# A two-block transformer layer on one core: the second MLP in four quarters, its down product in Strassen's form

## The chip, the cores and the metric

The kernel runs on 1 core of one Trainium2 chip. Times are device microseconds of one execution, the median of the runs shown.

## What is computed

The reference runs two transformer blocks over 512 tokens of width 1024, batch 1. Only the MLP of the second block is touched; all weights are float32.

```python
D_MODEL = 1024; SEQ = 512; D_FF_2 = 4 * D_MODEL
u = rmsnorm_2(x, norm_mlp_g[i]) @ w_up[i]                    # 512 x 1024 by 1024 x 4096
x = x + jnp.square(jax.nn.relu(u)) @ w_down[i]               # 512 x 4096 by 4096 x 1024
gate = jax.nn.sigmoid(rmsnorm_2(x, norm_ple_g[i]) @ w_ple_gate[i])
x = x + gate * (p[i].astype(x.dtype) @ w_ple_proj[i])
```

## The kernel before

Activations lie with features on the 128 partitions and the 512 tokens as columns: `xt` holds x in 8 chunks of 512 columns. A float32 product is made of three matmuls of a rounded type (fp32r). Each operand is split into a high part, its rounded value, and a low part, the remainder; `mm3` (line 648) issues high x high, high x low and low x high into one PSUM bank. For activations the parts are `h_hi` and `h_lo`, or halves of `big_r`; for weights `w_hi` and `w_lo`.

Weights come in panels of 128 x 2048 by SP's DMA into the two halves of `ring` (`loads`, line 604). Half a panel at a time, ScalarE casts them into `w_hi` (`hi`, line 1363, its copy is L1370) and POOL subtracts to `w_lo` (`low`, line 2800, its subtraction is L2807, 1024 columns). TensorE waits for POOL's count (`weights_here`), SP loads the next panel when both remainders are made. Each engine runs its own queue in the order written; engines meet only through semaphores.

The second MLP is made in two halves of 2048 hidden features, one after the other, up, down, up, down (lines 1322 to 1325). An up tile is 128 hidden features by 512 tokens, 8 steps of k, so 24 matmuls of 512 columns into bank 0 or 1 in turn; there are 16 in a half. `mlp_hidden` (line 2688) evacuates a tile on VectorE (relu times the row of inverse norms, L2694), ScalarE squares it twice (`squared_relu`, line 1941: once as it is, L1947, once rounded, L1949) and VectorE makes the remainder (L2697). A down tile is 128 features of x by 512 tokens with 16 steps of k, so 48 matmuls of 512 columns, 8 tiles in a half (`product_down`, line 743); `residual` (line 2036, L2043) adds it to `xt`. The last half's tiles go through `gained` (lines 2064 and 1430, `add_chunk` line 2045): besides the addition (L2052) ScalarE makes the chunk's high part times the next norm's gain (L1438) and its square (L1441), VectorE the low part (L2054) and the sum of squares (L2062), so that the gate product after it (`product_gained`, line 686) can start chunk by chunk. `token_sums` turns the sum of squares into the norm of each token.

## Time and profile before

| | |
|---|---|
| median of 3 runs | 1816.78 us (1816.75 to 1818.1) |
| span of the profiled execution | 1814.4 us |
| TensorE (PE) busy | 1786.4 us, 98% |
| VectorE (DVE) busy | 940.3 us, 52% |
| ScalarE (ACT) busy | 766.5 us, 42% |
| GpSimd (POOL) busy | 888.6 us, 49% |
| the MLP with its norm, from the first up tile | about 1411 to 1756 us of the span |

The profile is that of one execution. PE is TensorE's matmuls, PEld its weight loads, which overlap them; a matmul's record is longer than the distance to the next one, so a pace is read from starts. A line such as L639 or L2807 is that of a helper and stands for many places. "Idle before" in brackets at a row's end is how long the engine had nothing to do and what ended it. The granted clock is TensorE's, as a share of 2.4 GHz.

### The profile page before, as it was taken

The page shows a single profiled execution, that of the slowest core. Times are in us where ns is not written, and L with a number is a line of the kernel's source. Part 1 is how long each engine was busy: PE and PEld are TensorE (multiplying, and loading weights), DVE is VectorE, ACT ScalarE, POOL GpSimd, SP SyncE. Part 2 cuts the span into 40 slices and gives each one's busy share as a digit, 9 for nine tenths or more (in the row PEclk, how much of TensorE's full clock was granted, in tenths as well). Part 3 has the DMA queues.
Part 4 walks back from the last instruction along what each step waited for, and adds up shares of the span by engine and source line. Part 5 has one row for each costly group of instructions (what it writes and reads, how often), then busy time and mean ns, then how long its engine had stood idle before and what let it go on. Part 6 is the DMA issues. An engine that isn't in the chain of part 4 may idle for free.

```text
span 1814.4 us, 24188 instructions
## 1 busy us (share of the span) xinstructions
PE 1786.4 (98%) x8802; PEld 1479.8 (82%) x8802; DVE 940.3 (52%) x1316; ACT 766.5 (42%) x1395; POOL 888.6 (49%) x675
## 2 busy tenths in 40 slices
PE   8999999999999999999999999999999999999998
PEld 7887878888888888888877888887888888888886
DVE  7259997525568832875773211358665220022437
ACT  5357887444433322224345422378233432133223
POOL 5246866474444444444442654449544444444442
PEclk9999999999999999999999999999999999999999
DMA  5420000351123233234322122211232232222321
GB/s 197 140 93 24 25 1 24 101 178 70 60 89 107 92 116 116 96 112 139 103 83 70 47 93 92 93 47 57 77 107 98 83 103 92 93 93 96 113 92 47
DMA packets 24846, 161.51 MB, mean 89 GB/s; under 512 B 3008, under 2 KB 3520, under 8 KB 5952
## 3 DMA queue, kind: packets, MB, share of 16 engines
q1 hardware_dynamic: 24480, 158.89, 25.4%
q10 hardware_dynamic: 288, 1.57, 0.2%
q8 instruction: 50, 0.82, 0.2%
q14 instruction: 28, 0.23, 0.0%
HBM read 158.36 MB, written 2.10 MB: 88 GB/s over the span
## 4 chain that ended last, share of the span: by engine, by line
PE 92%; ACT 3%; DVE 3%; issue 1%; POOL 1%; DMA 0%; SPq 0%; DVEq 0%; ACTq 0%
PE psum L639 90%; PE psum L913 2%; DVE h_lo L2265 1%; ACT q_st L1645 1%; DVE negmax L2272 1%; ACT h_hi L1658 0%; ACT spare_r L1896 0%; ACT tmp L1886 0%; ACT q_st L1886 0%; DMA xt<-in_x 0%; DVE big L2759 0%; PE psum L1251 0%; POOL q_st L2851 0%; PE psum L1145 0%; DVE o_acc L2293 0%
## 5 line engine op out<-in xcount | busy, mean ns | idle before, releaser
L2807 POOL TENSOR_TENSOR w_lo<-ring,w_hi_r 128x1024 fp32r<-128x1024 f32 (+2 forms) x260 | 624.2, 2422 | 716.8 <-ACT w_hi_r L1370 716.8
L639 PE MATMUL psum<-h_hi,w_hi_r 128*128 128x512 f32 (+1 forms) x1208 | 469.6, 390 | 2.0 <-ACT h_hi L1516 0.8
L639 PE MATMUL psum<-big_r,w_hi_r 128*128 128x512 f32 (+1 forms) x1568 | 467.3, 381 | 0.9 <-DVE xt L2052 0.5
L639 PE MATMUL psum<-h_lo,w_hi_r 128*128 128x512 f32 (+1 forms) x1208 | 466.8, 388 | 0.0
L639 PE MATMUL psum<-h_hi,w_lo 128*128 128x512 f32 (+1 forms) x1208 | 466.6, 388 | 0.0
L1370 ACT CAST w_hi_r<-ring 128x1024 fp32r<-128x1024 f32 x286 | 284.2, 1042 | 346.7 <-PE psum L639 338.3
L639 PEld LDWEIGHTS psum<-big_r,w_hi_r 128*128 128x128 f32 x1568 | 289.9, 188 | 57.6 <-issue 1.4
L639 PE MATMUL psum<-big_r,w_lo 128*128 128x512 f32 (+1 forms) x784 | 298.3, 380 | 0.0
L639 PEld LDWEIGHTS psum<-h_hi,w_hi_r 128*128 128x128 f32 x1208 | 226.9, 188 | 51.3 <-issue 3.3
L639 PEld LDWEIGHTS psum<-h_hi,w_lo 128*128 128x128 f32 x1208 | 226.8, 188 | 46.5
L639 PEld LDWEIGHTS psum<-h_lo,w_hi_r 128*128 128x128 f32 x1208 | 226.9, 188 | 46.4 <-DVE h_lo L2152 0.5
L639 PEld LDWEIGHTS psum<-big_r,w_lo 128*128 128x128 f32 x784 | 147.4, 188 | 28.2
L2851 POOL TENSOR_SCALAR q_st<-q_st,coef,side 128x31 f32<-128x31 f32 (+4 forms) x192 | 101.4, 544 | 41.8 <-DVE coef L2286 41.1
L2043 DVE TENSOR_TENSOR xt<-psum,xt 128x512 f32 x16 | 11.1, 692 | 134.2 <-PE psum L639 134.2
L1728 ACT ACTIVATE o_acc<-tmp 128x512 f32<-128x512 f32 x22 | 13.9, 632 | 156.3 <-DVE tmp L2097 156.3
L2815 POOL TENSOR_TENSOR w_lo<-ring,w_hi_r 128x1024 fp32r<-128x1024 f32 (+1 forms) x24 | 54.8, 2305 | 45.2 <-ACT w_hi_r L1370 45.1
L1645 ACT ACTIVATE q_st<-psum,negmax 128x512 f32<-128x512 f32 (+3 forms) x128 | 67.1, 532 | 12.3 <-DVE negmax L2272 10.6
L913 PE MATMUL psum<-ident,q_st 128*128 128x128 f32 (+1 forms) x384 | 60.3, 276 | 6.4 <-DVE h_lo L2265 4.6
L639 PE MATMUL psum<-big_r 128*128 128x256 f32 (+3 forms) x288 | 65.2, 316 | 0.2 <-DVE q_st_r L2629 0.2
L2694 DVE SCALAR_TENSOR_TENSOR o_acc<-psum,rstd 128x512 f32<-128x512 f32 x32 | 22.1, 691 | 83.1 <-PE psum L639 83.1
L2097 DVE SCALAR_TENSOR_TENSOR tmp<-q_st,params,tmp 128x511 f32<-128x511 f32 (+2 forms) x68 | 61.3, 902 | 7.2 <-DVE tmp L2095 0.2
L1947 ACT ACTIVATE tmp<-o_acc 128x512 f32<-128x512 f32 x32 | 20.2, 632 | 103.1 <-DVE o_acc L2694 103.1
(362 smaller groups left out, 2463.4 us busy)
## 6 DMA issues: line engine op xcount, KB each, us to landing
ring<-in_panels SPq DMA_DIRECT2D x144, 1024.0 KB, 4.9
w_hi<-in_panels SPq DMA_DIRECT2D x2, 1024.0 KB, 4.8
out<-big SPq DMA_DIRECT2D x8, 256.0 KB, 2.4
ring<-in_panels SPq DMA_DIRECT2D x4, 256.0 KB, 7.0
xt<-in_x SPq DMA_DIRECT2D x4, 256.0 KB, 5.0
xt<-in_x SPq DMA_DIRECT2D x2, 512.0 KB, 8.0
big<-in_mem ACTq DMA_DIRECT2D x1, 1024.0 KB, 6.3
q_st<-in_ple ACTq DMA_DIRECT2D x1, 512.0 KB, 3.4
```

Source lines behind the costliest of these rows:

```text
L639: return nc.tensor.matmul(o, l, r, start=start, stop=stop, **kw)
L913: last = nc.tensor.transpose(psum[0:n, 4 + w % 2, c0:c0 + P], p[:, x * nk + k:x * nk + k + n], ident[:, :])
L1370: nc.scalar.copy(dst[:, p], ring[:, p]).then_inc(hi_done[j], 1)
L1645: last = nc.scalar.activation(p[:, cs], s_[:, cs], ACT.Exp, bias=small(negmax, part)[:, x:x + 1], accum_out=small(total, part)[:, x:x + 1])
L1947: nc.scalar.activation(tmp[:, b * S:(b + 1) * S], act_o[:, b * S:(b + 1) * S], ACT.Square) \
L2097: ins = V.scalar_tensor_tensor(out=o, in0=src, scalar=w, in1=o, op0=ALU.mult, op1=ALU.add)
L2265: V.tensor_tensor(nsa_block(1, part), psum[:, 4 + w % 2, 0:n].rearrange("p (k c) -> p k c", c=part["nh"] * P), plain(nsa_block(0, part)), ...
L2272: ins = V.tensor_reduce(small(negmax, part), s_, axis=AX_X, op=ALU.max, negate=True)
L2694: V.scalar_tensor_tensor(out=act_o[:, b * S:(b + 1) * S], in0=bank(b), scalar=0.0, in1=r_row[:, :], op0=ALU.max, op1=ALU.mult).then_inc(ev ...
L2807: g.tensor_tensor(w_lo[:, p], ring[:, p], plain(w_hi[:, p]), ALU.subtract) \
L2815: g.tensor_tensor(w_lo[:, p], ring[:, p], plain(w_hi[:, p]), ALU.subtract).then_inc(lo_done[j], 1)
L2851: last = g.tensor_scalar(p[:, cs], p[:, cs], small(coef, part)[:, x:x + 1], gates[:, 3 * head + part["br"]:3 * head + part["br"] + 1], ALU ...
```

## The change

The MLP is made in four quarters of 1024 hidden features. A quarter has 8 up tiles as before, then the down product of these 1024 features as two sets `j`, each for 4 chunks of x. In a set the weights are a 2 x 2 matrix of blocks (each two chunks of x by four steps of k), and the hidden features and tokens another; seven products of blocks take the place of eight (`M_PRODUCTS`: the weight block or sum, which of seven combinations of hidden blocks it meets, its bank, and whether it begins the bank or goes on in it). A product is 2 tiles x 4 steps of k x 3 matmuls of 256 columns, 24 in all.

What is added for that: VectorE makes the sums of hidden blocks after each pair of up tiles (`m_combine`) and splits all seven combinations with ScalarE (`m_hidden`); it makes four sums of weight blocks a set, 1024 columns each (`m_ahead`, written between its other steps), and after each product adds a bank into two half chunks of `xt` (`m_add`). Weights move in units of 1024 columns through four slots of `w_hi` and `w_lo`: ScalarE casts unit u + 4 when unit u is done (`m_next`), POOL makes the remainder of every unit (`M_DVE_LOW` is empty), SP loads blocks of 1024 columns. The sums of weights are written over raw blocks that are no longer wanted. The chunks of the next norm (`gate_chunk`, `gate_low`) are made during the last set, not after each tile.

The core of the diff; block offsets, home slots of the weights, the semaphores and the first two up tiles are left out.

```diff
+M_ORDER = (0, 4, 1, 5, 2, 6, 3, 7)
+M_PRODUCTS = (("L11", 0, 0, True), ("S1", 1, 2, True), ("S2", 4, 0, False), ("L12", 2, 1, True),
+              ("S3", 5, 0, False), ("S4", 3, 2, False), ("L22", 6, 0, False))
+M_ADDS = ((0, 0, 0), (1, 1, 2), (0, 1, 0), (0, 0, 1), (1, 1, 0), (0, 1, 2), (1, 0, 0))
+M_SUM = {"S1": 1, "S3": 2, "S2": 3, "S4": 4}
+SUB = 8 * P
+M_DVE_LOW = ()
...
+            for q in range(MQ):
+                before = mlp_down(q - 1, 1, 0)
+                for i in range(MUP):
+                    if i >= 4:
+                        m_low_wait(mlp_up(q, i - 4))
+                    elif q == 0:
+                        sp.wait_ge(lo_done[i // 2], 2 * (PAIR0["mix_out"] + 1) + 1 + i % 2)
+                    elif i < 2:
+                        m_low_wait(before + 1 + i)
+                        sp.wait_ge(m_sum, 4 * (2 * q - 1) + 3 + i)
+                    else:
+                        m_low_wait(before + 3 + i)
+                    m_load_up(q, i)
+                if q:
+                    m_low_wait(before + 4)
+                m_load_down(q, 0, "L11")
+                m_low_wait(mlp_up(q, 4))
+                m_load_down(q, 0, "L21")
+                m_low_wait(mlp_up(q, 5))
+                m_load_down(q, 0, "L22")
+                m_low_wait(mlp_up(q, 7))
+                m_load_down(q, 0, "L12")
+                m_low_wait(mlp_down(q, 0, 1))
+                sp.wait_ge(m_sum, 8 * q + M_SUM["S2"])
+                m_load_down(q, 1, "L11")
+                m_low_wait(mlp_down(q, 0, 2))
+                sp.wait_ge(m_sum, 8 * q + M_SUM["S4"])
+                m_load_down(q, 1, "L21")
+                m_low_wait(mlp_down(q, 0, 4))
+                m_load_down(q, 1, "L22")
+                m_low_wait(mlp_down(q, 0, 6))
+                m_load_down(q, 1, "L12")
...
+            pe.wait_ge(split_done, SPLIT0["mix"])
             product("mix_out", 2, lambda k: (chunk_r(8 + k), chunk_r(24 + k)))
-            product_gained("mlp_up_a", F2C // 8, "mlp2", lambda: token_sums(6, acc), lambda: spread_rows(5, r_tok))
-            product_down("mlp_down_a", HALF["mlp_a"], SPLIT0["mlp_a"])
-            product("mlp_up_b", F2C // 8, hk)
-            product_down("mlp_down_b", HALF["mlp_b"], SPLIT0["mlp_b"])
...
+            def m_weights(u):
+                pe.wait_ge(m_low[M_BY_DVE[u]], M_LOW[u])
+            def m_tile(u, b, k, first, last):
+                return mm3(bank(b), w(u % 4 * SUB + k * P), hk(k), first, last)
+            def m_product(q, j, p):
+                x, combo, b, begins = M_PRODUCTS[p]
+                m, u = 2 * q + j, mlp_down(q, j, p)
+                if p in (0, 1, 3) and m >= 2:
+                    pe.wait_ge(m_read, MSET * (m - 1))
+                elif p in (2, 4, 5, 6):
+                    pe.wait_ge(m_read, MSET * m + {2: 1, 4: 3, 5: 2, 6: 5}[p])
+                m_weights(u)
+                for n in range(2):
+                    for k in range(4):
+                        if n == 0 and j == 0:
+                            pe.wait_ge(m_comb_lo, 12 * q + 3 * k + (1 if p < 2 else 3))
+                        wk, rk = w(u % 4 * SUB + (4 * n + k) * P), m_operand(combo, k)
+                        o = psum[:, m_bank(q, j, b), n * 256:(n + 1) * 256]
+                        mm(o, wk[0], rk[0], begins and n == k == 0, False, skip_group_check=True)
+                        mm(o, wk[0], rk[1], False, False, skip_group_check=True)
+                        last = mm(o, wk[1], rk[0], False, n == 1 and k == 3, skip_group_check=True)
+                last.then_inc(m_done, 1)
...
+            for q in range(MQ):
+                for i in range(0 if q else 2, MUP):
+                    u = mlp_up(q, i)
+                    pe.wait_ge(m_relu, MUP * q + i - 1)
+                    m_weights(u)
+                    for k in range(KD):
+                        last = m_tile(u, i % 2, k, k == 0, k == KD - 1)
+                    last.then_inc(m_done, 1)
+                for j in range(2):
+                    for p in range(MSET):
+                        m_product(q, j, p)
+            pe.wait_ge(m_relu, MQ * MUP)
             product_gained("ple_g", 1, "ple2", lambda: token_sums(7, acc), lambda: spread_rows(6, r_tok))
             for n in range(4, KD - 1):
...
+            def m_cast(u):
+                key = m_key(u)
+                b = M_HOME[key]
+                if key[-1] in M_SUM:
+                    act.wait_ge(m_sum, 4 * (2 * key[0] + key[1]) + M_SUM[key[-1]])
+                else:
+                    act.wait_ge(m_full[b], M_FULL[key])
+                nc.scalar.copy(w_hi[:, m_slot(u)], m_raw(b)).then_inc(m_hi, 1)
             gain_of = lambda name: params[:, COL[name]:COL[name] + KD]
...
+            def m_next(u):
+                act.wait_ge(m_done, u + 1)
+                m_cast(u + 4)
+            def m_hidden(q, i):
+                n, k = MUP * q + i, i // 2
+                pair = 4 * q + k
+                act.wait_ge(m_relu, n + 1)
+                r = act_o[:, n % 2 * S:(n % 2 + 1) * S].rearrange("p (c t) -> p c t", t=256)
+                if i % 2 == 0:
+                    if pair >= 4:
+                        act.wait_ge(m_comb, 2 * (pair - 4) + 2)
+                    nc.scalar.activation(m_first(k)[:, 0:3:2, :], r, ACT.Square).then_inc(m_square, 1)
+                    m_next(mlp_up(q, i))
+                    act.wait_ge(m_comb, 2 * pair + 1)
+                    nc.scalar.copy(m_split(0, 0, 2, k), m_first(k)[:, 0:2, :]).then_inc(m_comb_hi, 1)
+                else:
+                    if pair >= 2:
+                        act.wait_ge(m_comb_lo, 3 * (pair - 2) + 2)
+                    nc.scalar.activation(m_second(k), r, ACT.Square).then_inc(m_square, 1)
+                    act.wait_ge(m_square, n + 1)
+                    nc.scalar.copy(m_split(0, 2, 2, k), m_second(k)).then_inc(m_comb_hi, 1)
+                    m_next(mlp_up(q, i))
+                    act.wait_ge(m_comb, 2 * pair + 2)
+                    nc.scalar.copy(m_split(0, 4, 3, k), m_turned).then_inc(m_comb_hi, 1)
...
+            def gate_chunk(n):
+                act.wait_ge(m_read, MSET * (2 * MQ - 1) + (0, 0, 0, 0, 6, 6, 7, 7)[n])
+                x = xt[:, n * S:(n + 1) * S]
+                nc.scalar.activation(h_hi[:, n * S:(n + 1) * S], x, ACT.Copy, scale=gain_of("ple2")[:, n:n + 1]) \
+                    .then_inc(gain_hi, 1)
+                act.wait_ge(squares, SQ0["ple2"] + n)
+                nc.scalar.activation(sqt[:, :], x, ACT.Square).then_inc(gain_sq, 1)
+            for q in range(MQ):
+                for i in range(MUP):
+                    m_hidden(q, i)
+                for j, p in itertools.product(range(2), range(MSET)):
+                    if (q, j) != (MQ - 1, 1):
+                        m_next(mlp_down(q, j, p))
+            last_set = mlp_down(MQ - 1, 1, 0)
+            for p in range(3):
+                m_next(last_set + p)
+                gate_chunk(p)
+            act.wait_ge(m_done, last_set + 4)
+            hi(PAIR0["ple_g"], 0, parts=(0,))
+            gate_chunk(3)
+            act.wait_ge(m_done, last_set + 5)
+            hi(PAIR0["ple_g"], 0, parts=(1,))
+            for n in range(4, KD):
+                gate_chunk(n)
+            act.wait_ge(m_done, last_set + MSET)
+            hi(PAIR0["ple_g"], 1)
             root(7, r_tok[:, :], bank(2, NT))
...
+            def m_evacuate(q, i):
+                n = MUP * q + i
+                dve.wait_ge(m_done, mlp_up(q, i) + 1)
+                if n >= 2:
+                    dve.wait_ge(m_square, n - 1)
+                V.scalar_tensor_tensor(out=act_o[:, n % 2 * S:(n % 2 + 1) * S], in0=bank(n % 2), scalar=0.0,
+                                       in1=r_row[:, :], op0=ALU.max, op1=ALU.mult).then_inc(m_relu, 1)
+            def m_combine(q, i):
+                k, pair = i // 2, 4 * q + i // 2
+                h = m_first(k)
+                dve.wait_ge(m_square, MUP * q + i + 1)
+                if i % 2 == 0:
+                    V.tensor_tensor(h[:, 1, :], h[:, 2, :], h[:, 0, :], ALU.subtract).then_inc(m_comb, 1)
+                    dve.wait_ge(m_comb_hi, 3 * pair + 1)
+                    V.tensor_tensor(m_split(1, 0, 2, k), h[:, 0:2, :], plain(m_split(0, 0, 2, k)), ALU.subtract) \
+                        .then_inc(m_comb_lo, 1)
+                    return
+                x = m_second(k)
+                if pair:
+                    dve.wait_ge(m_comb_hi, 3 * pair)
+                    dve.wait_ge(m_comb_lo, 3 * pair)
+                step(V.tensor_tensor(m_turned[:, 0:2, :], x[:, 1, :].unsqueeze(1).to_broadcast([P, 2, 256]), h[:, 1:3, :],
+                                     ALU.subtract))
+                settle()
+                V.tensor_tensor(m_turned[:, 2, :], x[:, 0, :], m_turned[:, 0, :], ALU.subtract).then_inc(m_comb, 1)
+                dve.wait_ge(m_comb_hi, 3 * pair + 2)
+                V.tensor_tensor(m_split(1, 2, 2, k), x, plain(m_split(0, 2, 2, k)), ALU.subtract).then_inc(m_comb_lo, 1)
+                dve.wait_ge(m_comb_hi, 3 * pair + 3)
+                V.tensor_tensor(m_split(1, 4, 3, k), m_turned, plain(m_split(0, 4, 3, k)), ALU.subtract) \
+                    .then_inc(m_comb_lo, 1)
+            def m_add(q, j, p):
+                rows, half_, b = M_ADDS[p]
+                n0 = (4 * j + 2 * rows) * S
+                x = xt[:, n0:n0 + 2 * S].rearrange("p (c t) -> p c t", t=S)[:, :, half_ * 256:(half_ + 1) * 256]
+                dve.wait_ge(m_done, mlp_down(q, j, p) + 1)
+                V.tensor_tensor(x, psum[:, m_bank(q, j, b), :].rearrange("p (c t) -> p c t", t=256), x, ALU.add) \
+                    .then_inc(m_read, 1)
+            def m_weights_sum(q, j, out_, x, y, op):
+                V.tensor_tensor(m_raw(M_HOME[q, j, out_]), m_raw(M_HOME[q, j, x]), m_raw(M_HOME[q, j, y]), op) \
+                    .then_inc(m_sum, 1)
+            def m_loaded(q, j, x):
...
+            def m_ahead(q, j, s):
+                n, u = 4 * (2 * q + j), mlp_down(q, j, 0)
+                if s == -4:
+                    for x in ("L11", "L21", "L22"):
+                        m_loaded(q, j, x)
+                    if j == 0:
+                        dve.wait_ge(m_low[0], M_LOW[mlp_up(q, 6)])
+                    else:
+                        dve.wait_ge(m_low[M_BY_DVE[mlp_down(q, 0, 5)]], M_LOW[mlp_down(q, 0, 5)])
+                    m_weights_sum(q, j, "S1", "L21", "L22", ALU.add)
+                    dve.wait_ge(m_sum, n + 1)
+                    m_weights_sum(q, j, "S3", "L11", "L21", ALU.subtract)
+                elif s == -3:
+                    m_weights_low(u + 1)
+                    dve.wait_ge(m_low[0], M_LOW[u])
+                    dve.wait_ge(m_sum, n + 2)
+                    m_weights_sum(q, j, "S2", "S1", "L11", ALU.subtract)
+                elif s == -2:
+                    m_weights_low(u + 2)
+                elif s == -1:
+                    m_weights_low(u + 3)
+                elif s == 0:
+                    dve.wait_ge(m_low[M_BY_DVE[u + 3]], M_LOW[u + 3])
+                    dve.wait_ge(m_sum, n + 3)
+                    m_weights_sum(q, j, "S4", "L12", "S2", ALU.subtract)
+                    m_weights_low(u + 4)
+                elif s == 1:
+                    m_weights_low(u + 5)
+            def gate_low(n):
+                dve.wait_ge(gain_hi, KD * FRESH["ple2"] + n + 1)
+                V.scalar_tensor_tensor(out=h_lo[:, n * S:(n + 1) * S], in0=xc(n), scalar=gain_of("ple2")[:, n:n + 1],
+                                       in1=plain(h_hi[:, n * S:(n + 1) * S]), op0=ALU.mult, op1=ALU.subtract) \
+                    .then_inc(gain_lo, 1)
+                dve.wait_ge(gain_sq, KD * FRESH["ple2"] + n + 1)
+                dve.wait_ge(squares, SQ0["ple2"] + n)
+                V.tensor_tensor(acc[:, :], acc[:, :], sqt[:, :], ALU.add).then_inc(squares, 1)
+            for q in range(MQ):
+                for i in range(MUP):
+                    m_evacuate(q, i)
+                    m_combine(q, i)
+                    if i >= 4:
+                        m_ahead(q, 0, i - MUP)
+                for j in range(2):
+                    if (q, j) == (MQ - 1, 1):
+                        clear_acc()
+                    for p in range(MSET):
+                        m_add(q, j, p)
+                        if p < 2:
+                            m_ahead(q, j, p)
+                        if j == 0 and p >= 3:
+                            m_ahead(q, 1, p - MSET)
+                        if (q, j) == (MQ - 1, 1) and 1 <= p < 6:
+                            gate_low(p - 1)
+            for n in range(5, KD):
+                gate_low(n)
             invert(8, r_tok[:, :])
...
+            low(PAIR0["mix_out"], 2)
+            for u in range(MQ * MU):
+                if not M_BY_DVE[u]:
+                    pool.wait_ge(m_hi, u + 1)
+                    g.tensor_tensor(w_lo[:, m_slot(u)], m_raw(M_HOME[m_key(u)]), plain(w_hi[:, m_slot(u)]), ALU.subtract) \
+                        .then_inc(m_low[0], 1)
+            low(PAIR0["ple_g"], 2)
```

## Rows read from the trace of the kernel before

**Rows 1.** The page, parts 1 and 4: busy time of TensorE, and the chain
```profile
PE 1786.4 (98%) x8802; PEld 1479.8 (82%) x8802; DVE 940.3 (52%) x1316; ACT 766.5 (42%) x1395; POOL 888.6 (49%) x675
PE 92%; ACT 3%; DVE 3%; issue 1%; POOL 1%; DMA 0%; SPq 0%; DVEq 0%; ACTq 0%
```

**Rows 2.** Busy time by stage: up, down, up, down, gate product; columns named first
```profile
core 0: us, PE busy (x) PEld busy (x) DVE busy (x) ACT busy (x) POOL busy (x), PEclk, DMA share, GB/s
1411.00:1499.00 88.00, 87.71 (x391) 72.41 (x391) 23.96 (x33) 34.41 (x50) 36.69 (x16) 1.00 0.28 96
1499.00:1581.50 82.50, 82.50 (x366) 68.31 (x365) 4.84 (x7) 14.02 (x14) 36.92 (x16) 1.00 0.29 101
1581.50:1673.00 91.50, 91.50 (x406) 75.75 (x405) 23.44 (x34) 35.57 (x50) 39.03 (x17) 1.00 0.27 92
1673.00:1756.00 83.00, 83.00 (x368) 68.73 (x367) 33.44 (x21) 22.03 (x28) 40.19 (x16) 1.00 0.30 101
1756.00:1802.00 46.00, 45.73 (x232) 38.73 (x231) 29.25 (x36) 18.06 (x27) 15.90 (x6) 1.00 0.06 24
```

**Rows 3.** Timeline (start us, us, engine, line): VectorE's additions of two down tiles
```profile
1516.86 0.69 DVE L2043 TENSOR_TENSOR xt<-psum,xt 128x512 f32 x1 [10.19 <-PE psum L639]
1527.73 0.69 DVE L2043 TENSOR_TENSOR xt<-psum,xt 128x512 f32 x1 [10.18 <-PE psum L639]
```

**Rows 4.** Timeline: 48 matmuls of 256 columns, who follows; tiles of the memory keys
```profile
1796.42 0.28 PE L639 MATMUL psum<-h_hi,w_hi_r 128*128 128x256 f32 x1
...
1802.17 0.95 PE L639 MATMUL psum<-ones,acc 128*128 128x1 f32 x8
1802.37 0.42 DVE L2714 TENSOR_TENSOR o_acc<-psum,rstd 128x256 f32<-128x256 f32 x1 [0.56 <-PE psum L639]
...
367.37 0.43 DVE L2128 TENSOR_TENSOR tmp<-psum,side 128x256 f32<-128x256 f32 x1 [2.19 <-PE psum L639]
...
370.25 0.42 DVE L2128 TENSOR_TENSOR tmp<-psum,side 128x256 f32<-128x256 f32 x1 [1.79 <-PE psum L639]
```

**Rows 5.** Timeline: one up tile's steps on VectorE, ScalarE and POOL
```profile
1440.59 0.69 DVE L2694 SCALAR_TENSOR_TENSOR o_acc<-psum,rstd 128x512 f32<-128x512 f32 x1 [2.59 <-PE psum L639]
1441.39 0.63 ACT L1947 ACTIVATE tmp<-o_acc 128x512 f32<-128x512 f32 x1 [4.27 <-DVE o_acc L2694]
1441.93 0.61 ACT L1949 ACTIVATE big_r<-o_acc 128x512 f32 x1
1442.45 1.99 ACT L1370 CAST w_hi_r<-ring 128x1024 fp32r<-128x1024 f32 x2
1442.71 0.69 DVE L2697 TENSOR_TENSOR big_r<-tmp,big_r 128x512 f32 x1 [1.44 <-ACT big_r L1949]
1443.56 4.76 POOL L2807 TENSOR_TENSOR w_lo<-ring,w_hi_r 128x1024 fp32r<-128x1024 f32 x2 [6.12 <-ACT w_hi_r L1370]
1446.03 0.69 DVE L2694 SCALAR_TENSOR_TENSOR o_acc<-psum,rstd 128x512 f32<-128x512 f32 x1 [2.62 <-PE psum L639]
```

**Rows 6.** Timeline: VectorE's steps on two SBUF operands beside POOL's remainders
```profile
1681.08 5.20 POOL L2807 TENSOR_TENSOR w_lo<-ring,w_hi_r 128x1024 fp32r<-128x1024 f32 x2 [4.28 <-ACT w_hi_r L1370]
...
1682.75 1.27 DVE L2054 SCALAR_TENSOR_TENSOR h_lo<-xt,params,h_hi  x1 [2.00 <-ACT h_hi L1438]
1683.95 2.88 DVE L2062 TENSOR_TENSOR acc<-acc,sqt 128x512 f32<-128x512 f32 x1
```

**Rows 7.** Groups by line and shape: VectorE's steps of 256 and 1024 columns
```profile
L2725 DVE TENSOR_TENSOR xt<-xt,tmp 128x256 f32<-128x256 f32 x2 | 0.9, 426 | 0.1
...
L2653 DVE TENSOR_TENSOR q_st_r<-q_st,q_st_r 128x1024 fp32r<-128x1024 f32 x1 | 1.5, 1514 | 0.0
```

**Rows 8.** The page, part 6: a panel's load from issue to landing
```profile
ring<-in_panels SPq DMA_DIRECT2D x144, 1024.0 KB, 4.9
```

**Rows 9.** Waits of TensorE from 1410 to 1760 us, the only one
```profile
PE psum L639 <- DVE o_acc L2694: 0.3, 1, 0.3
```

## What I predict

> **What bounds the kernel now.** I read the busy shares and the chain of waits first, to see which engine sets the end; then the table of the MLP's stages, to see whether that holds there; then single rows of those stages, for the price of each step. TensorE is busy 98% of the span and is 92% of the chain that ended last [rows 1]. In the four MLP stages it is busy 344.7 of 345.0 us, at a granted clock of 1.00 (2.4 GHz), while VectorE works 86 us, ScalarE 106 and POOL 153 [rows 2]. So the MLP is bound by TensorE alone, and the other three have room: work taken off TensorE shortens the kernel, if what pays for it stays inside that room. The question of this change is whether it does.
>
> The profiled execution has a span of 1814.4 us; the runs have a median of 1816.8, so 2.4 us lie around the span. I make the sum against the span and add those 2.4 back. A measurement of this kernel can tell about 0.2%, some 3.6 us, from no change.
>
> **TensorE's part.** A tile of the down product takes 48 matmuls of 512 columns in 10.87 us [rows 3], 0.2266 each; 16 tiles are 174.0 us. The change makes 8 sets x 7 products x 24 matmuls = 1344 of 256 columns. Two places of the trace show these, weight loads included: 48 in 5.75 us at the end, and a tile of 24 every 2.88 us where the memory keys are made [rows 4]. So 56 products are 161.3 us: a gain of 12.7 us, an eighth of the columns less what a short matmul costs more. The up products stay at 24 x 0.2266 = 5.44 us a tile [rows 5].
>
> **What must stay beside it.** POOL's remainders are of 1024 columns before and after, 2.38 us each (4.76 for two [rows 5]), and 88 in place of 64: 32 for the up tiles as before, 56 for the products in place of 32. ScalarE's casts go with them, one for each. VectorE gets new work: per up tile the blocks' sums and their remainders, per set four sums of weight blocks of 1024 columns and seven additions into x. The price is in how these two engines meet. An addition of two SBUF operands on VectorE asks at 1683.95, just after POOL has begun its second remainder; POOL ends at 1686.28 and VectorE at 1686.83 [rows 6]. So it stood still until POOL's instruction was over and needed 0.55 us more; the same kind of instruction takes 0.69 when POOL is idle (1442.71 [rows 5]). The one before it (1682.75, 1.27 us) held POOL up in turn: POOL's pair took 5.20, not 4.76. They take turns, an instruction each. An instruction of VectorE with one operand in PSUM is not held: 0.69 at 1446.03, inside POOL's pair [rows 5]. In the old MLP the two rarely meet; in the new one nearly every subtraction of a tile asks while POOL works on the weights that ScalarE has just cast.
>
> **An up tile's steps on VectorE, now in one queue.** As [rows 5] show: VectorE's end to ScalarE's start 0.11, ScalarE's instructions of 512 columns 0.54 apart, its end to VectorE 0.17, a cast's start to POOL's start 1.11, one tile to the next 5.44 us. TensorE's end to VectorE is 0.20 [rows 4]. By columns VectorE takes 0.43 for 256 [rows 7] and 0.69 for 512, so 0.95 for 768 and 1.22 for 1024; a row of 1024 has 1.51 [rows 7], which bounds it above.
> Even tile, from the start of its evacuation: evacuation to 0.69; square on ScalarE 0.80 to 1.43; the weights' cast begins at 1.34 and POOL's remainder runs 2.45 to 4.83. VectorE's difference runs 1.60 to 2.03, ScalarE's copy of the two blocks is behind the cast, 2.34 to 2.96. VectorE asks for the blocks' remainder at 3.13, waits for POOL until 4.83 and ends at 5.38. Odd tile: square to 1.43, copy to 2.12, cast from 2.05; VectorE's two differences and first remainder 1.60 to 3.47; POOL 3.47 to 5.85; ScalarE's second copy (768 columns) 3.05 to 3.90; VectorE asks at 4.07, waits until 5.85 and ends at 6.65.
> A pair of tiles is thus 12.0 us on VectorE, of which 3.5 are waits for POOL, against 10.88 on TensorE. VectorE is the slower one. Behind its steps are queued the next tile's evacuation, on which TensorE's bank depends, and the first additions of the down stage.
>
> **What that costs a quarter.** Four pairs are 48.0 us, and m_ahead puts three sums of 1024 columns into tiles 4 and 5 (3.9 with their semaphores): 51.9. VectorE starts when tile 0 is done, 5.66 after the quarter began, and so ends at 57.6. Product 0 stops at its last k until tile 6's blocks are split (51.0; TensorE is there at 45). Product 2 needs tile 7's blocks and, in the same queue, the addition of product 0: 58.4. TensorE alone would begin product 2 at 43.5 + 5.8 = 49.3. Loss 9.1 us. In the first quarter tiles 0 and 1 end together, so VectorE has no spare tile of lead: 51.9 + 0.8 against 0.75 for the first evacuation, six tiles and two products, 39.2; loss 13.5.
>
> **Inside set 0.** After product 3's addition VectorE makes two sums for set 1 ahead of product 4's addition, and product 6 waits for that one, since it goes on in the same bank. From product 3's end: addition 0.2 to 0.9, POOL's running remainder to about 3.1, first sum to 4.4, POOL's next to 6.75, second sum to 8.0, addition to 8.7. Product 6 is due at 5.8. Loss 3.0. Nothing like it is in the trace; the bounds are nothing (no wait for POOL: addition done at 4.2) and 3.2 (a whole remainder before each sum). I take 3.0, since POOL has 14 x 2.38 = 33 us of work in the 40 of two sets and always has one queued. Set 1 has no such sums, and I find no loss in it.
>
> **The last set and the end.** VectorE gets two more subtractions or additions for each of products 1 to 5 (the next norm's low part and square sum), each open to a wait for POOL; products 4 and 6 then wait about 3.2 and 2.2 us. Before, one chunk was left after the last tile and TensorE lost 0.3 us from there to its last tile (the last row of [rows 2]). Now chunks 5 to 7 follow the last product on two engines, and the token sums wait some 2.3. Together 7.7, between 0 and 12.
>
> **Other queues.** SP's loads are half as large and wait for single remainders and sums; the bytes are the same. The tightest are two blocks of set 1, let go by a sum that ends 2.9 us before product 3 does and read 3.1 us after it: 6 us, where one load of their joint size landed in 4.9 [rows 8]. I cost them at nothing; up to 2 us later the first sum would meet POOL's next remainder instead of this one, and product 4's addition comes no later. What ScalarE adds (copies of 512 and 768 columns) lies in the walk above.
>
> **Sum.** -12.7 + 13.5 + 3 x 9.1 + 4 x 3.0 + 7.7 = +47.8. Span 1862.2, time 1864.6: I predict **1864 us**.
>
> **Rivals.**
> 1. *TensorE's gain stands* (faster). The point that decides is whether VectorE's pair of tiles stays under 10.88. Take both waits for POOL away (remainder at once after 3.13 and 4.07): 3.8 + 5.0 = 8.8. Then VectorE ends tile 7 at 49, product 2 begins 0.6 late, product 6 on time: -12.7 + 4 x 0.6 + 1 = -9.3, 1807 us. For it: most of the old subtractions took 0.69. Against: those did not meet POOL; those in [rows 6] did.
> 2. *Half the waits.* Pair 10.3 us, TensorE keeps its pace until the sums in tiles 4 and 5; product 2 begins 3.6 late. -12.7 + 4 x 3.6 + 4 x 3.0 + 7.7 = +21.4: 1838 us. It needs VectorE to reach its remainder before POOL starts every second time; in my walk POOL is 0.6 ahead both times.
> 3. *The clock falls.* TensorE's longest wait in the MLP so far is 0.3 us [rows 9], and the granted clock is 1.00 throughout [rows 2]; the change makes it stand some 6 us at product 0. If it then runs at 1.2 GHz, the rest of product 0 and product 1 (39 matmuls) take 9.4 us at twice the pitch and not 4.7, of which 2.7 were a wait anyway: +2 a quarter, +8, 1873 us. The Trainium skill, "TensorE: Matmul & The Clock Gate", section "Why this matters for your kernels", warns that gaps between bursts of matmuls bring the clock down to half; no row of this trace has a gap in the MLP to try it on.
> 4. *The sums of 1024 columns at 1.51* and a worse last set: +4 x 0.9 + 4, 1872 us; it adds to 3 rather than excludes it.
>
> **How the numbers follow.** My walk as it stands (1850 to 1870): 0.45. With the clock or the dearer sums (1870 to 1882): 0.27. Half the waits (1830 to 1850): 0.16. The gain stands: 0.08 faster and 0.02 within 0.2%. Worse than 1882: 0.02. Range 1834 to 1882, which leaves the last two and the lower edge of the half case out. Faster 0.08, same 0.02, slower 0.90. The weight on slower rests on [rows 6] and on the order of the queue, which leave VectorE over TensorE's pace by a tenth; only if they met less often than the walk says would it come out the other way.
>
> **What would show it.** Right: matmuls of 256 columns 0.12 apart within a product; in the up stages VectorE busy nearly all the time and subtractions of 512 and 768 columns at 2.2 to 2.6 us; TensorE waiting in each quarter about 6 us at product 0, 2.7 at product 2 and 3 at product 6, always for VectorE, 60 us in all. Wrong: VectorE idle between tiles, TensorE's waits under 20 us together, or waits that name POOL's remainders or the loads.

## The result, and the profile after

The changed kernel takes 1852.4 us in the median (1851.4 to 1853.6), the one before 1816.8: a ratio of 1.0195 (95% interval 1.0181 to 1.0210). The forecast was 1864 us in a range of 1834 to 1882, with 0.90 on slower. Direction and mechanism held; the loss is 36 us where I had worked out 48, and the prices of the end of the MLP and of the slow clock were wrong (below). The profiled execution has a span of 1851.4 us.

The page, parts 1 and 4, to set beside [rows 1]:

```profile
PE 1794.2 (97%) x9378; PEld 1512.4 (82%) x9378; DVE 1106.6 (60%) x1452; ACT 805.2 (43%) x1435; POOL 955.5 (52%) x699
PE 78%; DVE 7%; issue 6%; ACT 5%; DMA 1%; POOL 1%; DVEq 0%; SPq 0%; ACTq 0%; POOLq 0%
```

TensorE was 92% of the chain and is now 78%; VectorE, ScalarE and issue have gone from 7% to 18%. No engine looks overloaded by its share, VectorE and POOL with 60% and 52% least of all. The stages show more. The second quarter in three stretches (up tiles, products 0 to 2, the other products), columns as in [rows 2]:

```profile
1510.00:1548.00 38.00, 38.00 (x169) 31.49 (x168) 28.10 (x27) 15.08 (x21) 14.39 (x6) 1.00 0.22 73
1548.00:1562.00 14.00, 9.86 (x61) 9.54 (x60) 10.96 (x11) 6.06 (x8) 7.61 (x3) 0.76 0.13 38
1562.00:1600.00 38.00, 36.18 (x291) 35.54 (x291) 20.66 (x18) 13.33 (x13) 31.10 (x14) 1.00 0.37 121
```

TensorE runs through its up tiles (38.00 of 38.00) and pays where they hand over to the products: 4.1 us idle there, and the clock at 0.76 on the mean. In the third stretch it loses 1.8 us, at product 6. The waits of TensorE in the whole MLP (engine, line, waited for: us, times, longest):

```profile
PE psum L802 <- DVE big_r L2974: 15.9, 4, 4.2
PE psum L802 <- DVE xt L2997: 8.2, 5, 2.0
PE psum L802 <- DVE o_acc L2963: 2.5, 4, 1.9
PE psum L802 <- DVE h_lo L3048: 2.5, 3, 1.3
PE psum L802 <- DVE acc L3053: 1.1, 1, 1.1
```

All 30 us are waits for VectorE, where there was one wait of 0.3 us before [rows 9]: four at product 0's last k (L2974 is an even tile's remainder), the others for its additions (L2997), evacuations and, at the end, the next norm's parts.

Quarters are measured from one first evacuation to the next (1418.31, 1510.60, 1603.16, 1697.28, and 1804.82 for the gate product's first). TensorE alone needs 8 x 5.44 + 14 x 2.88 = 83.8 us for one, 79.3 for the first, whose first tiles are partly done by then, and, by the run with short POOL instructions below (91.6 less its wait), some 90.4 for the last with what follows it. The quarters took 92.3, 92.6, 94.1 and 107.5: losses of 13.0, 8.8, 10.3 and 17.1, together 49.2, against 60.5 forecast. With the gain of 12.7 that makes +36.5.

**VectorE and POOL in an up tile.** Timeline of a pair of tiles (start us, us, engine, line); L2963 evacuates, L2974, L2986 and L2988 are VectorE's remainders, L3320 is POOL's; TensorE's and the loads' rows are left out here:

```profile
1418.31 0.69 DVE L2963 SCALAR_TENSOR_TENSOR o_acc<-psum,rstd 128x512 f32<-128x512 f32 x1 [6.12 <-PE psum L802]
...
1419.03 0.63 ACT L2185 ACTIVATE big<-o_acc 128x512 f32<-128x512 f32 x1 [0.91 <-DVE o_acc L2963]
...
1419.69 0.43 DVE L2972 TENSOR_TENSOR big<-big 128x256 f32<-128x256 f32 x1 [0.70 <-ACT big L2185]
...
1420.51 0.62 ACT L2188 CAST big_r<-big 128x512 fp32r<-128x512 f32 x1
...
1420.68 2.40 POOL L3320 TENSOR_TENSOR w_lo<-ring,w_hi_r 128x1024 fp32r<-128x1024 f32 x1 [6.67 <-ACT w_hi_r L1686]
1421.16 2.47 DVE L2974 TENSOR_TENSOR big_r<-big,big_r 128x512 fp32r<-128x512 f32 x1 [1.04 <-ACT big_r L2188]
1423.55 0.68 DVE L2963 SCALAR_TENSOR_TENSOR o_acc<-psum,rstd 128x512 f32<-128x512 f32 x1
...
1425.99 0.68 DVE L2986 TENSOR_TENSOR big_r<-big,big_r 128x512 fp32r<-128x512 f32 x1
...
1426.57 2.40 POOL L3320 TENSOR_TENSOR w_lo<-ring,w_hi_r 128x1024 fp32r<-128x1024 f32 x1 [3.50 <-ACT w_hi_r L1686]
1427.26 2.52 DVE L2988 TENSOR_TENSOR big_r<-tmp,big_r 128x768 fp32r<-128x768 f32 x1 [0.58 <-ACT big_r L2197]
1429.71 0.68 DVE L2963 SCALAR_TENSOR_TENSOR o_acc<-psum,rstd 128x512 f32<-128x512 f32 x1
```

This is the forecast's walk. L2974 asks at 1421.16, 0.48 us after POOL has begun, POOL ends at 1423.08 and VectorE at 1423.63: 0.55 behind it, as in [rows 6]. L2988 has the same fate. L2986, of the same 512 columns as L2974, reaches its turn before POOL and takes 0.68. A pair of tiles is 11.40 us (1418.31 to 1429.71), over TensorE's 10.88. The Trainium skill, "SBUF — State Buffer", section "Who interferes with whom", says that VectorE with two operands in SBUF contends with a GpSimd instruction that reads SBUF, that the order of issue decides which of them waits, and that with at most one SBUF operand, outside its two-port modes, VectorE doesn't contend. The rows agree: 2.47 against 0.68, and L2997, with its bank in PSUM, keeps a mean of 0.684 over its 56 times.

**From up tiles to products**, second quarter:

```profile
1548.84 0.40 PE L802 MATMUL psum<-big_r,w_hi_r 128*128 128x256 f32 x2
...
1553.86 0.80 PE L802 MATMUL psum<-big_r,w_hi_r 128*128 128x256 f32 x2 [4.14 <-DVE big_r L2974]
...
1554.45 0.41 PE L802 MATMUL psum<-big_r,w_lo 128*128 128x256 f32 x1
1554.66 0.63 PE L802 MATMUL psum<-big_r,w_hi_r 128*128 128x256 f32 x2
...
1557.43 2.50 DVE L2988 TENSOR_TENSOR big_r<-tmp,big_r 128x768 fp32r<-128x768 f32 x1 [0.58 <-ACT big_r L2197]
...
1559.86 0.68 DVE L2997 TENSOR_TENSOR xt<-psum,xt 128x512 f32<-128x512 f32 x1
...
1560.86 0.40 PE L802 MATMUL psum<-big_r,w_hi_r 128*128 128x256 f32 x2
```

Product 0 starts at 1548.48, stops after nine matmuls and goes on at 1553.86, then at a pitch of 0.213 us (1554.45 to 1554.66), which is 1.2 GHz; from 1559 on it is 0.12 again. Product 2 may begin when VectorE has added product 0 (1559.86 to 1560.54). TensorE comes to it without a wait at 1560.86. Due was 1548.48 + 5.75 = 1554.23: 6.6 us late.

**Product 6**, same quarter:

```profile
1564.50 11.44 POOL L3320 TENSOR_TENSOR w_lo<-ring,w_hi_r 128x1024 fp32r<-128x1024 f32 x4 [2.30 <-ACT w_hi_r L1686]
...
1568.90 1.45 DVE L3001 TENSOR_TENSOR ring<-side,ring 128x1024 f32<-128x1024 f32 x1 [1.39 <-DMA ring<-in_panels]
...
1570.39 3.31 DVE L3001 TENSOR_TENSOR side<-ring,side 128x1024 f32<-128x1024 f32 x1
...
1573.62 0.68 DVE L2997 TENSOR_TENSOR xt<-psum,xt 128x512 f32<-128x512 f32 x1
...
1574.36 0.51 PE L802 MATMUL psum<-big_r,w_hi_r 128*128 128x256 f32 x2 [1.82 <-DVE xt L2997]
```

Two weight sums stand ahead of product 4's addition (1573.62); the first waits for its load, the second for POOL's row of four. Product 6 was due at 1572.37 and comes 2.0 late.

**The clock in the third quarter.** There product 6 waits 1.98 us, and behind it the granted clock falls once more (two windows of 5 us, the clock is the third column from the end):

```profile
1666.97 0.50 PE L802 MATMUL psum<-big_r,w_hi_r 128*128 128x256 f32 x2 [1.98 <-DVE xt L2997]
...
1665.00:1670.00 5.00, 3.02 (x18) 3.03 (x19) 5.00 (x4) 0.28 (x1) 3.55 (x2) 0.82 0.01 4
1670.00:1675.00 5.00, 5.00 (x38) 5.00 (x37) 1.40 (x3) 2.29 (x3) 4.16 (x2) 0.84 0.34 108
```

From 1668.15 to 1671.32 TensorE runs at 1.2 GHz and waits for nobody: 1.6 us, by which this quarter is longer than the second (94.1 against 92.6).

### The profile page after: what moved, and what is told of

The parts are those of the page before. It is cut to its first block, busy times and chain, and to the rows that moved or that the text cites. A ratio compares the mean times of both kernels' runs of the same rounds, so it can differ in the third digit from the quotient of the medians.

```text
span 1851.4 us, 25231 instructions
## 1 busy us (share of the span) xinstructions
PE 1794.2 (97%) x9378; PEld 1512.4 (82%) x9378; DVE 1106.6 (60%) x1452; ACT 805.2 (43%) x1435; POOL 955.5 (52%) x699
## 4 chain that ended last, share of the span: by engine, by line
PE 78%; DVE 7%; issue 6%; ACT 5%; DMA 1%; POOL 1%; DVEq 0%; SPq 0%; ACTq 0%; POOLq 0%
PE psum L802 76%; PE psum L1076 2%; DVE ring L3001 1%; ACT w_hi_r L1686 1%; DVE o_acc L2963 1%; DMA ring<-in_panels 1%; DVE side L3001 1%; ACT big_r L2197 1%; DVE h_lo L2534 1%; DVE acc L3053 1%; DVE negmax L2541 0%; ACT q_st L1875 0%; ACT big_r L2188 0%; ACT h_hi L1888 0%; DVE h_lo L3048 0%
## 5 line engine op out<-in xcount | busy, mean ns | idle before, releaser
L3177 POOL TENSOR_TENSOR w_lo<-ring,w_hi_r 128x1024 fp32r<-128x1024 f32 (+2 forms) x196 | 469.0, 2414 | 520.2 <-ACT w_hi_r L1583 520.2
L802 PE MATMUL psum<-big_r,w_hi_r 128*128 128x256 f32 (+1 forms) x1952 | 482.8, 340 | 25.0 <-DVE big_r L2974 15.9
L802 PEld LDWEIGHTS psum<-big_r,w_hi_r 128*128 128x128 f32 x1952 | 342.5, 195 | 64.1 <-DVE big_r L2974 16.7
L802 PE MATMUL psum<-big_r,w_lo 128*128 128x256 f32 (+1 forms) x976 | 330.2, 338 | 0.0
L1583 ACT CAST w_hi_r<-ring 128x1024 fp32r<-128x1024 f32 x222 | 220.5, 1041 | 221.9 <-PE psum L802 216.7
L3320 POOL TENSOR_TENSOR w_lo<-ring,w_hi_r 128x1024 fp32r<-128x1024 f32 x76 | 192.9, 2559 | 137.3 <-ACT w_hi_r L1686 137.3
L802 PEld LDWEIGHTS psum<-big_r,w_lo 128*128 128x128 f32 x976 | 190.2, 195 | 18.2
L1686 ACT CAST w_hi_r<-ring 128x1024 fp32r<-128x1024 f32 x76 | 78.5, 1046 | 98.2 <-DVE ring L3001 65.9
L2997 DVE TENSOR_TENSOR xt<-psum,xt 128x512 f32<-128x512 f32 x56 | 37.9, 684 | 46.6 <-PE psum L802 46.6
```

The lines of the kernel that those rows point to most:

```text
L802: return nc.tensor.matmul(o, l, r, start=start, stop=stop, **kw)
L1583: nc.scalar.copy(dst[:, p], ring[:, p]).then_inc(hi_done[j], 1)
L1686: nc.scalar.copy(w_hi[:, m_slot(u)], m_raw(b)).then_inc(m_hi, 1)
L2997: V.tensor_tensor(x, psum[:, m_bank(q, j, b), :].rearrange("p (c t) -> p c t", t=256), x, ALU.add) \
L3177: g.tensor_tensor(w_lo[:, p], ring[:, p], plain(w_hi[:, p]), ALU.subtract) \
L3320: g.tensor_tensor(w_lo[:, m_slot(u)], m_raw(M_HOME[m_key(u)]), plain(w_hi[:, m_slot(u)]), ALU.subtract) \
```

## The experiments

The theory: the loss is VectorE's queue, made too slow because its steps on two SBUF operands wait out POOL's long instructions. The rivals: that VectorE's new work is too much in itself; that TensorE's clock does it; that another wait stands behind. All ratios are to the kernel before, with a 95% interval.

**POOL's instruction made short.** Each remainder covers 128 of 1024 columns.

```diff
-  g.tensor_tensor(w_lo[:, m_slot(u)], m_raw(...), plain(w_hi[:, m_slot(u)]), ALU.subtract)
+  g.tensor_tensor(w_lo[:, m_slot(u)][:, 0:P], m_raw(...)[:, 0:P], plain(w_hi[:, m_slot(u)])[:, 0:P], ALU.subtract)
```

> In the MLP POOL makes the remainder of only 128 of each unit's 1024 columns, so seven eighths of every remainder are left out; waits, casts and matmuls stay. If VectorE is held by POOL's long instruction, its two waits in a pair of up tiles go, the pair falls from 11.4 us to about 8.0 (asked 2.85 and 3.71 us after the evacuation, 0.6 and 0.8 us of work), TensorE's waits at products 0, 2 and 6 vanish, the clock stays at 1.00 and the time is about 1807 us. If VectorE's own work and its round trips with ScalarE set the pace, the pair stays above 10.9 us and the time above 1845.

1805.3 us, 0.993 [0.992, 0.995]. TensorE waits 0.2 us in the quarters and 0.8 at the end; the quarters are 79.5, 83.9, 83.9 and 91.6. VectorE's instructions are all still there, and so is ScalarE's order:

```profile
1522.15 0.47 POOL L3320 TENSOR_TENSOR w_lo<-side,w_hi_r 128x128 fp32r<-128x128 f32 x1 [4.30 <-ACT w_hi_r L1686]
...
1522.62 0.69 DVE L2974 TENSOR_TENSOR big_r<-q_st,big_r 128x512 fp32r<-128x512 f32 x1 [1.03 <-ACT big_r L2188]
```

L2974 takes 0.69 in place of 2.47. So TensorE's gain is real and whole, and POOL's length is what took it: 47 us lie between this run and the changed kernel, and the length of POOL's remainders is all that differs. VectorE's work alone fits.

**POOL's instruction in two halves** of 512 columns, the same work.

```diff
+  for x in range(2):
+      cs = slice(x * SUB // 2, (x + 1) * SUB // 2)
+      last = g.tensor_tensor(w_lo[:, m_slot(u)][:, cs], m_raw(...)[:, cs], plain(w_hi[:, m_slot(u)])[:, cs], ALU.subtract)
+  last.then_inc(m_low[0], 1)
```

> POOL makes each remainder of 1024 columns in two instructions of 512; nothing else changes. If a held instruction of VectorE gets its turn at the end of POOL's instruction, its wait falls from about 1.9 to 0.7 us, the pair of up tiles to about 9.2 us, under TensorE's 10.88: product 0 no longer waits, about 1828 us. If what counts is the port's total time, the two instructions cost POOL some 0.2 us a unit more and the time is 1852 or slower.

1835.1 us, 1.009 [1.008, 1.011], nearer to the first figure. VectorE slips in between the halves:

```profile
1524.04 3.27 POOL L3322 TENSOR_TENSOR w_lo<-ring,w_hi_r 128x512 fp32r<-128x512 f32 x2 [3.12 <-ACT w_hi_r L1686]
...
1524.73 1.43 DVE L2988 TENSOR_TENSOR big_r<-tmp,big_r 128x768 fp32r<-128x768 f32 x1 [0.58 <-ACT big_r L2197]
```

1.43 in place of 2.52, and POOL needs 3.27 for the two. VectorE waits out one POOL instruction at a time: 17 of the 47 us come back although POOL's work as a sum is no less. That the other 30 are POOL's work as a sum isn't shown by this run.

**TensorE kept busy at product 0**, with 33 matmuls of 256 columns (11 x 3) into a bank that nobody reads, ahead of its last k.

```diff
+  if (p, j, n, k) == (0, 0, 0, 3):
+      pe.wait_ge(m_read, 2 * MSET * q)
+      for x in range(11):
+          mm3(psum[:, 7, 0:256], w(u % 4 * SUB), m_operand(0, 0), True, True)
```

> 33 matmuls of 256 columns into a bank that nobody reads stand ahead of product 0's last step, 4.0 us in the wait of 4.2, so that TensorE does not stand still there. If the fallen clock is hidden behind VectorE (product 2 waits for VectorE's queue anyway), the clock stays at 1.00 in products 0 and 1, product 2 waits some 2 us instead, and the time is within 2 us of 1852. If the stretches at half clock cost what they seem to (39 matmuls at twice the pitch a quarter), it is 1840 or less.

1851.5 us, 1.019 [1.017, 1.020]: no gain. In the second quarter the clock no longer falls (windows), and product 2 still waits for VectorE's addition of product 0 (timeline):

```profile
1550.00:1555.00 5.00, 4.74 (x39) 4.53 (x39) 3.42 (x3) 1.97 (x3) 2.43 (x1) 1.00 0.34 105
1555.00:1560.00 5.00, 4.49 (x38) 4.28 (x36) 3.68 (x5) 3.89 (x5) 2.55 (x2) 1.00 0.02 5
...
1560.58 0.68 DVE L3001 TENSOR_TENSOR xt<-psum,xt 128x512 f32<-128x512 f32 x1
...
1561.32 0.51 PE L802 MATMUL psum<-big_r,w_hi_r 128*128 128x256 f32 x2 [1.83 <-DVE xt L3001]
```

The quarter takes 92.63 us at full clock and took 92.56 with the fallen one. So at product 0 the fall of the clock is an effect of the wait, and what it costs lies beside VectorE's queue. The run doesn't free the whole MLP of it: in the other quarters and at the end the clock still falls behind other waits (0.66 in the window from 1655 to 1660).

**The weight sums cut to 128 columns**, POOL at full length.

```diff
-  V.tensor_tensor(m_raw(M_HOME[q, j, out_]), m_raw(M_HOME[q, j, x]), m_raw(M_HOME[q, j, y]), op)
+  c = slice(0, P)
+  V.tensor_tensor(m_raw(...out_)[:, c], m_raw(...x)[:, c], m_raw(...y)[:, c], op)
```

> The changed kernel with its weight sums cut to 128 of 1024 columns (the rest of each sum is left out). It prices the sums apart from the up tiles' splitting, with POOL at full length. A quarter loses 3 sums of 1.22 us in tiles 4 and 5, and the two in set 0; if VectorE's queue is what counts, product 2 comes 3.4 us earlier in each quarter and product 6 2.0 us earlier, 4 x 5.4 = 22: 1830 us. Rival: POOL's remainders set the pace whatever stands between them (VectorE only waits in another place): 1845 or more.

1831.4 us, 1.008 [1.007, 1.010]; expected was 1830. Without the sums 21 of the 47 us go. The other 26 lie with what is left on VectorE beside POOL: the splitting of blocks and, in the last quarter, the next norm's parts (102.2 us there against 91.6 with short POOL instructions; 87.6 against 83.9 in the second). VectorE's pair of up tiles is still over TensorE's pace (11.38 us from the evacuation at 1515.82 to the one at 1527.20), and in the second quarter product 0 still waits 1.4 us and product 2 1.8.

**ScalarE's block copies ahead of the weights' cast**, so that VectorE reaches its remainder before POOL starts.

```diff
-  m_next(mlp_up(q, i))
   act.wait_ge(m_comb, 2 * pair + 1)
   nc.scalar.copy(m_split(0, 0, 2, k), m_first(k)[:, 0:2, :]).then_inc(m_comb_hi, 1)
+  m_next(mlp_up(q, i))
...
-  m_next(mlp_up(q, i))
   act.wait_ge(m_comb, 2 * pair + 2)
   nc.scalar.copy(m_split(0, 4, 3, k), m_turned).then_inc(m_comb_hi, 1)
+  m_next(mlp_up(q, i))
```

> ScalarE's queue alone is changed: in an up tile it copies the blocks that VectorE waits for first and casts the next weights after that, so that VectorE asks for its remainder before POOL begins its own. All work stays. By the theory that POOL's head start is what costs: pair of up tiles about 8.1 us on VectorE, no wait at products 0 and 2, the 2 us at product 6 and the last set's 8.5 us stay: about 1820 us. By the rival that the port is simply full (POOL 2.4 us a unit, whoever is first), POOL's remainders come later by what VectorE gains and TensorE waits for weights instead: 1845 or more.

1841.9 us, 1.014 [1.012, 1.015], between the two figures and nearer to the rival's; the second quarter is as long as before (92.6). The up tiles are free as hoped (L2974 0.69, L2988 0.96, and VectorE idle before evacuations), but the collision has moved to the sums and to set 0:

```profile
1533.46 3.35 DVE L3001 TENSOR_TENSOR ring<-side,ring 128x1024 f32<-128x1024 f32 x1
...
1554.25 3.41 DVE L3001 TENSOR_TENSOR ring<-ring,side 128x1024 f32<-128x1024 f32 x1 [1.85 <-POOL w_lo L3320]
...
1564.81 2.25 DVE L3001 TENSOR_TENSOR ring<-side,ring 128x1024 f32<-128x1024 f32 x1 [5.36 <-DMA ring<-in_panels]
```

POOL's later remainders hold up the fourth sum, that one holds back casts and loads behind it, and the first sum of set 1 then waits 5.4 us for its load: in the second quarter TensorE loses 1.3 us at product 2, 0.5 at product 4 and about 4 at product 6. Moving one step frees one place; VectorE and POOL still have to share.

**Set 1's sums behind three products**, one after each of the additions 3, 4 and 5, in place of two and one.

```diff
+                if s == (-4 if j == 0 else -3):
                     dve.wait_ge(m_sum, n + 1)
                     m_weights_sum(q, j, "S3", "L11", "L21", ALU.subtract)
-                elif s == -3:
+                if s == (-3 if j == 0 else -2):
...
```

> The same work in another order: of the second set's three weight sums one is made behind product 3's addition, one behind product 4's, one behind product 5's (before: two behind product 3's, one behind product 4's). If product 6 starts 2.0 us late in each quarter because its addition stands behind the second sum in VectorE's queue, four times 2.0 us go: 1844 us. Rival: the later sums hold up what is queued behind them on ScalarE and POOL (the cast of product 2 of the second set), and TensorE waits there instead: 1850 or more.

1847.5 us, 1.017 [1.016, 1.019]. Product 6 no longer waits, as expected; of the 8 us expected, 5 came back. Part of the rest is what the rival named, in another place: product 4 of set 1 now waits 0.60, 0.36, 0.97 and 2.2 us in the four quarters.

**Remainders given to VectorE.** First those of products 1 to 5, by the list that the change left empty:

```diff
-M_DVE_LOW = ()
+M_DVE_LOW = (1, 2, 3, 4, 5)
```

> VectorE makes the remainders of products 1 to 5 of each set, 1024 columns in about 1.2 us, in place of POOL (2.4 us); the up tiles' and those of products 0 and 6 stay on POOL. If the loss comes from POOL's long instruction, which VectorE's waits out, it shrinks although VectorE gets 10 more instructions a quarter: of the four pairs of up tiles only the first two and one tile still meet POOL, product 2 begins some 4.6 us late in place of 6.6, product 6 on time: about 1835 us. Rival: VectorE's queue is too long in itself, whatever POOL does: 12 us more of work a quarter would show as 1855 us or more.

1835.5 us, 1.010 [1.008, 1.012], as expected: with ten more instructions a quarter VectorE is done earlier. That rules out that its work is too much in itself. Then those of up tiles 4 to 7 as well:

```diff
-        by_dve.append(x >= 0 and x % MSET in M_DVE_LOW)
+        by_dve.append(4 - MUP <= x < 0 or x >= 0 and x % MSET in M_DVE_LOW)
...
                     m_evacuate(q, i)
+                    if 1 <= i < 5:
+                        m_weights_low(mlp_up(q, i + 3))
                     m_combine(q, i)
```

> As the run with products 1 to 5 on VectorE, and the remainders of up tiles 4 to 7 too, each behind the evacuation of the tile three before, where VectorE waits for ScalarE's square anyway. POOL then works in the up stage on product 0's weights alone. If the meeting of the two engines is the whole cause, a pair of up tiles takes VectorE about 8.5 us with 2.4 of remainders in it, product 2 begins nearly on time in all quarters but the first, and the time comes near to that of the run in which POOL's remainders were cut to 128 columns (1805 us): 1806 to 1815. Rival: VectorE's queue is too long in itself: 1845 or more.

1827.5 us, 1.006 [1.004, 1.007]: better, but a miss against 1806 to 1815. In the up tiles of the second quarter one remainder of VectorE still met POOL (2.50 us), and products 0 and 6 still wait 0.8 us each. The largest wait comes from what I had not looked at, the order behind the tiles:

```profile
1548.25 1.22 DVE L3011 TENSOR_TENSOR w_lo<-ring,w_hi_r 128x1024 fp32r<-128x1024 f32 x1
...
1549.38 0.68 DVE L2997 TENSOR_TENSOR xt<-psum,xt 128x512 f32<-128x512 f32 x1
...
1550.12 0.50 PE L802 MATMUL psum<-big_r,w_hi_r 128*128 128x256 f32 x2 [2.54 <-DVE xt L2997]
```

Product 3's remainder (1548.25), not needed for another 5 us, stands ahead of product 0's addition, for which product 2 waits 2.5 us.

**All of it in an order by need.** VectorE takes 15 remainders a quarter and POOL 7 (not 9, as the expectation has it), each a step behind its cast; additions come first; set 1's sums are spread; block copies are ahead of casts. The core of the edit, set against the changed kernel:

```diff
+        by_dve.append(4 - MUP <= x <= 0 or x >= 0 and x % MSET in M_DVE_LOW)
...
                     m_evacuate(q, i)
+                    if i >= 1:
+                        m_weights_low(mlp_up(q, i + 3))
                     m_combine(q, i)
...
+                if s == 0:
                     m_weights_low(u + 3)
-                elif s == 0:
+                if s == 1:
+                    m_weights_low(u + 4)
...
                     m_weights_sum(q, j, "S4", "L12", "S2", ALU.subtract)
-                    m_weights_low(u + 4)
-                elif s == 1:
+                if s == 2:
                     m_weights_low(u + 5)
```

> All that the runs before point to, together: VectorE makes the remainders of up tiles 4 to 7 and of set 0's product 0 and of products 1 to 5 of each set, each one step behind its cast (after the next tile's evacuation, or after the next product's addition); the additions into x stand ahead of the remainders and of the fourth weight sum; set 1's three sums behind three different products; ScalarE's block copies ahead of the weights' cast. POOL is left with 9 of 22 remainders a quarter and meets no instruction of an up tile from tile 2 on. By VectorE's steps (evacuation 0.62 apart, remainder or sum 1.14, an up tile's own 1.1 to 3.0) tiles 4 to 7 take it 18.7 us in TensorE's 21.8, so product 2 is on time in each quarter. If nothing else hides behind, TensorE's gain of 12.7 us is left but for the last set and the end (3 to 5 us): 1808 to 1811 us. Rival: the loads of 512 KB, let go later by VectorE, or VectorE's order against ScalarE's, give new waits: 1816 or more.

1812.1 us, 0.9976 [0.9965, 0.9986], 1 us above the range expected. The same with the casts ahead of the block copies, as the change has them:

> The same, but ScalarE's weight cast ahead of its block copy, as the changed kernel has it. With POOL out of the up tiles the copy ends some 1.0 us later in each, and VectorE waits 0.6 to 1.0 us for it, but it no longer starts behind POOL for that. If the cast's place cost time only through POOL's start, this is as fast as the other (within 2 us); if the wait itself matters, tiles 4 to 7 take VectorE 3.2 us more, 21.9 in 21.8, and it loses 1 to 3 us a quarter: 1812 to 1820.

1812.3 us, 0.9976 [0.9966, 0.9985]: no difference, and the first three quarters are the same within 0.02 us. The cast's place mattered only through POOL's start behind it. What was left is two waits, a sum that waited for its load ahead of product 4's addition (0.87 us in each of the four quarters), and one in the last set:

```profile
1745.84 0.50 PE L802 MATMUL psum<-big_r,w_hi_r 128*128 128x256 f32 x2 [2.01 <-DVE xt L2997]
```

**These two moved**: set 1's first sum behind product 4's addition, and in the last set the low parts of chunks 2, 3 and 4 behind the additions of products 4 and 5.

```diff
-                if s == -4:
+                if s == (-3 if j else -4):
...
-                        if (q, j) == (MQ - 1, 1) and 1 <= p < 6:
-                            gate_low(p - 1)
+                        if (q, j) == (MQ - 1, 1):
+                            for n in {1: (0,), 2: (1,), 4: (2,), 5: (3, 4)}.get(p, ()):
+                                gate_low(n)
```

> The spread version with ScalarE's block copies first, and two steps moved: set 1's first weight sum stands behind product 4's addition (before, ahead of it: it waited 3.2 us for its load there and product 6 came 0.9 us late in three quarters), and in the last set the low part of chunk 2 stands behind product 4's addition, chunks 3 and 4 behind product 5's (before, product 6 came 2.0 us late behind chunk 2's). If these are what was left, 3 x 0.9 + 2.0 = 4.7 us go, less up to 1 at the end: 1807.5 to 1808.5 us. Rival: the later sums hold up the casts of products 1 and 2 of set 1, or the end takes it back: 1812 or more.

1811.1 us, 0.9966 [0.9954, 0.9978], the fastest kernel here that does all the work. The quarters have no wait left (79.5, 83.9, 83.9), but the expectation is missed: only 1 of the 4.7 us shows in the time. In the profiles the first three quarters are 3.4 us shorter together than in the run before, the last with the end 0.8 longer (96.4 against 95.6), and 1.9 us of difference lie ahead of the MLP, where the two kernels are the same. At the end product 6 is on time, so chunks 5 to 7 are now the late ones, and the clock falls after them (the waits, and two windows behind; the clock is the third column from the end):

```profile
PE psum L802 <- DVE h_lo L3048: 1.9, 3, 0.9
...
1750.00:1755.00 5.00, 3.55 (x16) 2.44 (x15) 3.38 (x6) 4.01 (x6) 1.95 (x1) 0.89 0.23 93
1755.00:1760.00 5.00, 5.00 (x18) 3.94 (x17) 0.00 (x0) 0.00 (x0) 2.75 (x2) 0.77 0.27 59
```

## Why the prediction was right, and what was mis-sized

**TensorE's gain** of 12.7 us stood: with POOL short, the time is 11 us under the kernel before, with 1 us of waits.

**The meeting of VectorE and POOL** was read rightly from [rows 6]: one instruction in turn, and VectorE ends 0.55 us after POOL. The whole forecast hung on that row, and the run with short POOL instructions shows that without it the change is a gain.

**VectorE's pair of tiles** was mis-sized, 12.0 us against 11.40, and this one term explains the difference at product 2 in the second quarter. I took 0.11 and 0.17 us from one engine's end to the next one's start, from [rows 5]. Here it is 0.03 both ways (VectorE ends 1419.00, ScalarE starts 1419.03 and ends 1419.66, VectorE 1419.69). Each odd tile also had its third remainder end 6.23 after its evacuation, not 6.65, since POOL started at 3.02 and not 3.47. Four pairs at 0.6 are 2.4 us: product 2 is 6.6 us late where I had 9.1. In the first quarter the loss is 13.0 where 13.5 and 3.0 were forecast.

**Product 6** lost 2.0 and not 3.0. I gave the second sum a whole remainder to wait for, which it got (3.31); the first one waited 1.39 for its load and met almost no POOL (1.45). The loads, which I had costed at nothing, did come 1.4 us late, in a place where POOL would have held VectorE as long.

**The end**: the last quarter with it lost 17.1 where 9.1 + 3.0 + 7.7 were forecast; if its middle lost as the second one's (8.8), the end lost 8.3. That this is near 7.7 is luck, for its parts were not. In the last set I had products 4 and 6 wait 3.2 and 2.2 us; by the starts of the matmuls they came 0.2 and 1.6 late. Behind the last product I had 2.3; there some 6.5 were lost: waits of 2.5 for the low parts of the chunks and 1.1 for the sum of squares, restarts, and eight matmuls of 512 columns at 0.427 us, half clock, which cost 1.6.

**The clock.** Rival 3 came to pass, but not at its price. After the waits of about 4 us the granted clock of 5 us windows fell to 0.71 and 0.60 (1550 to 1560), with 0.213 us between matmuls, which is 1.2 GHz. The Trainium skill, "TensorE: Matmul & The Clock Gate", section "Why this matters for your kernels", warns that gaps between bursts of matmuls bring the clock down, and the trace agrees. My +2 us a quarter was wrong all the same. It took half clock for all 39 matmuls up to product 2; the trace shows some 23, from 1553.86 to 1559. Product 2 began 0.1 to 0.8 us after VectorE's addition in the four quarters, so little showed there, and with matmuls in the gap the second quarter stayed as long (92.63 against 92.56). What I had not forecast is half clock where no queue hides it: 1.6 us behind product 6 of the third quarter and 1.6 at the end.

My sum had 60 us of losses, nearly all as waits; 30 us of waits are shown and 49 of loss. By the starts of its matmuls TensorE stood still, restarts with it, for 33 us and lost some 14 at half clock, most of these beside VectorE's queue. In the second quarter 4.3 us of wait and 2.3 us of half clock make the 6.6.

**The rivals.** "The gain stands" is the run with short POOL instructions, 1805 against the 1807 forecast. "Half the waits", 1838, lies near the 1835 for two half instructions, but that is luck: it was priced for another way, and there not every second meeting was missed, each was cut short.

**How full the two engines are together.** Worked out from rows of after: a quarter's 22 remainders on POOL at 2.40 are 52.8 us, VectorE's steps on two SBUF operands 4 x 3.9 for pairs of tiles and 8 x 1.22 for sums, 25.4. Together 78 of the 83.8 us that TensorE needs, and on such steps the rows show the two taking turns. With 15 remainders on VectorE at 1.22 it is 60 us. In the second case an order was found without a wait in the first three quarters. In the first case 78 is still less than 83.8, so the sum leaves little room but doesn't forbid one; the two orders tried (casts last, sums spread) left a loss of 25 and 31 us against the kernel before, and no run tried them together.

Open: why hand-overs are 0.03 here and 0.11 to 0.17 in [rows 5]; the stage before is written as a loop and this one is not, but no run tries that apart. And the last 6 us between 1811 and 1805 were looked at only so far as the last set shows them.

## What to carry to other kernels

Before giving VectorE new work on two SBUF operands, add up its time and POOL's on such operands as one resource, per stage, and compare that with the bounding engine's time; busy shares of 60% and 52% hid that here. When the sum comes near it (78 of 83.8 us here, where some 9 us a quarter were lost; 60 of 83.8 lost nothing in the first three quarters once the order was right), give the work to the faster of the two (a remainder of 1024 columns took 1.22 us on VectorE and 2.40 on POOL), and cut POOL's long instructions, since VectorE waits out a whole one. Then put each in-order queue in the order of need: the addition that TensorE waits for goes ahead of the remainder that is wanted two products later.

## What the runs showed of the hardware that I had not expected

- VectorE gets its turn between two queued POOL instructions: 1.43 us for 768 columns with POOL's halves on both sides, 2.52 with one long one, 0.96 alone.
- A late engine hides a slow one: TensorE at 1.2 GHz for some 5 us at product 0 moved the second quarter by less than 0.3 us. Where nothing was late, 17 matmuls at 1.2 GHz cost 1.6 us.
- Waits of 0.72, 0.90, 0.30 and 1.15 us within 6 us at the end were followed by a granted clock of 0.89 and 0.77; a single wait of 2.01 us ahead of product 6, with one of 1.15 nine us later, by 1.00 throughout. What decides between the two isn't settled here.
